# Another order for the first three chunks and their loads, and another split of the last outputs, in an eight-core hybrid decoder layer

**Profiler page.** The page is one execution under the profiler, slowest core; times in us unless marked ns, Lnnn a source line. Parts: engine busy times, 40 slices in busy tenths (PEclk is TensorE's granted clock), DMA queues, the critical chain, the costliest instruction groups (busy, mean ns, idle before and its releaser), DMA issues.

```text
span 662.9 us, 12671 instructions; the slowest of 8 cores (659.4 to 662.9 us)
## 1 busy us (share of the span) xinstructions
PE 579.2 (87%) x3266; PEld 276.0 (42%) x3266; DVE 372.9 (56%) x1134; ACT 355.2 (54%) x830; POOL 372.8 (56%) x502
## 2 busy tenths in 40 slices
PE   0169877999999999999999999999989999999965
PEld 0123433544444444444444444444444444444432
DVE  1036633866766555655565667655565556566635
ACT  2234146663546666666656565656666665655342
POOL 2136163555656666766666565656666666666640
PEclk9999898999999999999999999999999999999998
DMA  8999999535545555554445545455554443443334
GB/s 136 194 314 209 197 187 193 141 96 115 126 112 144 142 145 143 105 145 133 133 127 142 134 127 137 120 136 144 144 134 123 126 134 91 110 112 84 85 104 158
DMA packets 112013, 92.53 MB, mean 140 GB/s; under 512 B 89800, under 2 KB 95304, under 8 KB 111944
## 3 DMA queue, kind: packets, MB, share of 16 engines
q1 hardware_dynamic: 103928, 79.15, 43.9%
q0 software_dynamic: 8016, 12.58, 12.8%
HBM read 65.76 MB, written 16.78 MB: 125 GB/s over the span
## 4 chain that ended last, share of the span: by engine, by line
POOL 37%; DMA 17%; PE 16%; DVE 13%; issue 12%; ACT 2%; POOLq 1%; DVEq 1%; SPq 0%; ACTq 0%
DMA qkT<-qk 12%; POOL xb L342 7%; POOL qk L317 5%; DVE tmpz L980 5%; POOL qk L316 5%; POOL vln L308 5%; DMA stage<-w_ada 5%; POOL lnr L300 4%; POOL gnr L324 4%; DVE lnst L885 3%; PE pr L413 3%; PE pq L481 2%; PE p L413 2%; POOL rstd L292 2%; PE pq L413 2%
## 5 line engine op out<-in xcount | busy, mean ns | idle before, releaser
L413 PE MATMUL pr<-w_in_sb,hT 128*128 128x512 bf16 x760 | 174.9, 380 | 0.0
L725 ACT ACTIVATE vh<-pr,lnb,lnr 128x128 f32<-128x128 f32 x120 | 45.2, 458 | 186.7 <-POOL lnb L302 186.7
L413 PE MATMUL p<-w_in_sb,hT 128*128 128x512 bf16 x520 | 123.5, 381 | 0.2 <-ACT vh L725 0.2
L413 PE MATMUL pq<-w_in_sb,hT 128*128 128x512 bf16 x512 | 117.6, 382 | 1.9 <-DVE tmpz L980 1.8
L413 PEld LDWEIGHTS pr<-w_in_sb,hT 128*128 128x128 bf16 x760 | 73.8, 98 | 90.1 <-issue 4.6
L474 PE MATMUL pq<-w_out_sb,yT 128*128 128x512 bf16 x480 | 108.5, 379 | 0.0
L297 POOL TENSOR_TENSOR lnr<-lnmv,eps 128x4 f32<-128x4 f32 x32 | 6.4, 199 | 177.3 <-DVE lnmv L889 177.3
L971 DVE TENSOR_SCALAR zra<-zss 128x1 f32<-128x1 f32 x32 | 6.8, 213 | 165.3 <-ACT junk L759 165.3
L704 ACT ACTIVATE hT<-hT,shT,gsT 128x128 bf16<-128x128 bf16 x200 | 79.6, 493 | 0.0
L413 PEld LDWEIGHTS pq<-w_in_sb,hT 128*128 128x128 bf16 x512 | 48.5, 98 | 57.6 <-issue 4.5
L474 PEld LDWEIGHTS pq<-w_out_sb,yT 128*128 128x128 bf16 x480 | 47.0, 98 | 56.6
(11 more groups left out here) (136 smaller groups left out, 798.2 us busy)
## 6 DMA issues: line engine op xcount, KB each, us to landing
xf<-x SPq DMA_DIRECT2D x32, 512.0 KB, 4.0
xb<-x SPq DMA_DIRECT2D x32, 512.0 KB, 3.3
out<-xb SPq DMA_DIRECT2D x32, 512.0 KB, 2.7
w_in_sb<-w_in POOLq DMA_DIRECT2D x10, 512.0 KB, 28.3
stage<-w_ada POOLq DMA_DIRECT2D x8, 512.0 KB, 13.4
stage<-w_ada POOLq DMA_DIRECT2D x2, 1024.0 KB, 52.0
xb<-w_in SPq DMA_DIRECT2D x3, 512.0 KB, 11.8
gp<-w_in SPq DMA_DIRECT2D x2, 512.0 KB, 15.1
```

What stands on the lines that cost most here:

```text
L413: ins = e.matmul(ps, lhsT=hT[c % 3][:, k, :], rhs=w_in[:, k, col0:col0 + 512], start=(k == 0), stop=(k == 7))
L725: ins = e.activation(out=vh[:, qs], in_=b_gv(c)[:, qs], func=AF.Identity, scale=lnr[c % 2][:, q:q + 1], bias=lnb[c % 2][:, q:q + 1])
```

**Starting point.**

- time, median of 3 runs (lowest, highest): 667.33 us (664.33, 736.08)
- profiled execution, time / span of its slowest core: 664.64 us / 662.9 us
- spans of the eight cores: 659.4 to 662.9 us
- mean granted TensorE clock of a core, share of full: 0.986 to 0.995
- busy, share of the span: TensorE / its weight loads / VectorE / ScalarE / GpSimd: 87% / 42% / 56% / 54% / 56%
- TensorE busy in 60 to 120 us of the span: 48.5 of 60 us
- TensorE busy in 630 to 660 us: 19.6 of 30 us
- DMA engines' busy share in 60 to 120 us: 0.99 to 1.12

**Computes.**

```python
mod = jnp.einsum('bd,de->be', jax.nn.silu(c), w_ada) + b_ada
shift, scale, gate = jnp.split(mod, 3, axis=-1)
h = rmsnorm(x, g_pre) * (1.0 + scale[:, None, :]) + shift[:, None, :]
proj = jnp.einsum('bsd,de->bse', h, w_in)                       # 1024 -> 7 x 512
gu, gv, gg, rq, rk, rv, rg = jnp.split(proj, PROJ_SPLITS, axis=-1)
# gMLP, per chunk of 128 positions and group of 128 columns:
#   (gu * (tril(w_s) @ group_layernorm(gv) + b_s)) * silu(gg)
# retention, 4 heads of 128, per chunk: q, k rotary;
#   o = (q k^T * decay) v + decayed q @ state;  state = gamma^128 * state + k^T (decayed v)
#   group_layernorm(o) * silu(rg)
y = jnp.concatenate([y_gmlp, y_ret], axis=-1)
y = rmsnorm(jnp.einsum('bsm,md->bsd', y, w_out), g_post)
return x + gate[:, None, :] * y
```

**Patch.** The order of instructions of every engine is another for chunks 0 to 2; the loads of x for chunks 4 to 7 are issued after the `w_gg` and `w_gu` parts of the weights have landed; q|k of chunk 2 is transposed by TensorE and copied by ScalarE, where a DMA transpose was; the scores of chunk 0 have bank p7. At the end, outputs 28 to 31 have a pair of banks each (pr, pq, ps, pt), and the halves of outputs 28 and 30 stand on either side of `o_(31)` and of the transposition of y 31. The arithmetic is the same.

```diff
         pq = es.enter_context(nc.psum_tensor("pq", [128, D], F32))
         pr = es.enter_context(nc.psum_tensor("pr", [128, D], F32))
-        p4, p5, p6, p7 = [es.enter_context(nc.psum_tensor(f"p{i}", [128, 512], F32)) for i in range(4, 8)]
+        ps = es.enter_context(nc.psum_tensor("ps", [128, D], F32))
+        pt = es.enter_context(nc.psum_tensor("pt", [128, D], F32))
...
         pq0, pq1, p2, p3 = pq[:, 0:512], pq[:, 512:1024], pr[:, 0:512], pr[:, 512:1024]
-        p4, p5, p6, p7 = p4[:], p5[:], p6[:], p7[:]
+        p4, p5, p6, p7 = ps[:, 0:512], ps[:, 512:1024], pt[:, 0:512], pt[:, 512:1024]
         b_qk = lambda c: (pr[:], pq[:], pr[:])[c] if c < N0 else pq[:]
+        b_sc = lambda g: p7 if g == 0 else p3
...
-        b_z = lambda c: pr[:] if c in (G - 4, G - 2) else pq[:]
+        b_z = lambda c: {G - 4: pr[:], G - 2: ps[:], G - 1: pt[:]}.get(c, pq[:])
...
-            if g < 2:
+            if g < 3:
                 e.wait_ge(s_["act_qkT"], g + 1)
             elif g == G - 1:
-                e.wait_ge(s_["act_qkT"], 3)
+                e.wait_ge(s_["act_qkT"], 4)
             else:
-                e.wait_ge(d_["qkT"], 16 * (g - 1))
+                e.wait_ge(d_["qkT"], 16 * (g - 2))
...
-        b_yT = lambda c: p5 if c == 0 else p4
+        b_yT = lambda c: {0: p5, G - 1: p6}.get(c, p4)
...
             load(wsTf[:], wsT_d[:, :], "c1")
             load(lngB[:], lng_d[:, :], "c2")
             front(3)
+            e.wait_ge(s_["dve_s4"], 3)
+            load(s4b[:], s4[1:2, :], "s4")
+
+            e.wait_ge(d_["w_gg"], 32)
             front(4)
             front(5)
-            front(6)
-            front(7)
-            e.wait_ge(s_["dve_s4"], 3)
-            load(s4b[:], s4[1:2, :], "s4")
-            e.wait_ge(d_["w_gg"], 32)
+            e.wait_ge(d_["w_gu"], 32)
             for k in range(4):
-                if k == 2:
-                    qk_transpose(2)
                 if k >= 2:
                     e.wait_ge(s_["act_wo"], k - 1)
                 load(wo_stage[k % 2][:], wout_d[(4 + k) * 128:(5 + k) * 128, :], f"wo{k % 2}")
+                if k >= 2:
+                    front(4 + k)
             load(xb[0][:], x_d[0:128, :], "xb0")
             for s in range(N0, G + LO + 1):
                 if XT <= s + 2 < G:
...
             e.dma_start(out=w_out[:, 0:4, :], in_=wout_d[0:512, :].rearrange("(k p) c -> p k c", p=128)).then_inc(d_["w_o"], 16)
             rs(3)
-            rs(4)
             e.wait_ge(d_["c2"], 16)
             rot(0)
-            rs(5)
             rot(1)
             lnr_(0)
-            rot(2)
             gnr_(0)
             ln(0)
             lnr_(1)
+            lnr_(2)
             ln(1)
-            lnr_(2)
+            gnr_(1)
+            rot(2)
             yr(0)
-            gnr_(1)
+            ln(2)
+            rs(4)
             yr(1)
-            ln(2)
+            rs(5)
             for s in range(N0, G + LO + 1):
                 g, c = s - 1, s - LO
                 if s < G:
...
             def qk_transpose(g):
                 e.wait_ge(s_["pool_rot"], g + 1)
                 for h in range(8):
-                    ins = e.transpose(p3.bitcast(BF16)[:, h * 128:(h + 1) * 128], qk[g % 2][:, h * 128:(h + 1) * 128], identb[:])
+                    ins = e.transpose(b_sc(g).bitcast(BF16)[:, h * 128:(h + 1) * 128], qk[g % 2][:, h * 128:(h + 1) * 128], identb[:])
                 ins.then_inc(s_["pe_qkT"], 1)
             def scores(g):
...
                 for h in range(4):
                     hs = slice(h * 128, (h + 1) * 128)
-                    ins = e.matmul(p3[:, hs], lhsT=qkT[:, 512 + h * 128:512 + (h + 1) * 128], rhs=qkT[:, hs], start=True, stop=True)
+                    ins = e.matmul(b_sc(g)[:, hs], lhsT=qkT[:, 512 + h * 128:512 + (h + 1) * 128], rhs=qkT[:, hs], start=True, stop=True)
                 ins.then_inc(s_["pe_sc"], 1)
...
                     ins = e.transpose(b_yT(c).bitcast(BF16)[:, k * 128:(k + 1) * 128], y[c % 2][:, k * 128:(k + 1) * 128], identb[:])
                 ins.then_inc(s_["pe_yT"], 1)
+            def out_half(c, half):
+                for k in range(8):
+                    ins = e.matmul(b_z(c)[:, half * 512:(half + 1) * 512], lhsT=yT[c % 3][:, k * 128:(k + 1) * 128],
+                                   rhs=w_out[:, k, half * 512:(half + 1) * 512], start=(k == 0), stop=(k == 7))
+                ins.then_inc(s_["pe_z"], 1)
+
             def out(c):
                 wait_yT(e, c)
-                for half in range(2):
-                    for k in range(8):
-                        ins = e.matmul(b_z(c)[:, half * 512:(half + 1) * 512], lhsT=yT[c % 3][:, k * 128:(k + 1) * 128],
-                                       rhs=w_out[:, k, half * 512:(half + 1) * 512], start=(k == 0), stop=(k == 7))
-                    ins.then_inc(s_["pe_z"], 1)
+                out_half(c, 0)
+                out_half(c, 1)
             def first_q0k0(k):
                 e.wait_ge(d_[f"wq{k}"], 16)
...
             project(b_v(0), 0, O_RV, "pe_v")
             e.wait_ge(s_["dve_shgs"], 3)
             project(b_v(1), 1, O_RV, "pe_v")
-            e.wait_ge(s_["dve_rot"], 3)
...
             e.wait_ge(s_["dve_hT"], 3)
             kv(0)
             e.wait_ge(d_["w_gv"], 32)
+            e.wait_ge(s_["dve_rot"], 3)
...
             e.wait_ge(d_["w_rg"], 32)
             e.wait_ge(s_["dve_rot"], 2)
             project(b_rg(0), 0, O_RG, "pe_rg")
+            project(b_rg(1), 1, O_RG, "pe_rg")
             e.wait_ge(s_["act_on"], 1)
             o_(1)
-            project(b_rg(1), 1, O_RG, "pe_rg")
             e.wait_ge(s_["act_vh"], 1)
...
             project(b_gg(1), 1, O_GG, "pe_gg")
             e.wait_ge(s_["act_vh"], 3)
             project(b_gg(2), 2, O_GG, "pe_gg")
+            e.wait_ge(s_["dve_T"], 2)
+            x_transpose(3)
             e.wait_ge(d_["w_gu"], 32)
...
             mix(0)
             e.wait_ge(s_["act_rg"], 2)
             project(b_u(1), 1, O_GU, "pe_u")
-            e.wait_ge(s_["dve_T"], 2)
-            x_transpose(3)
             mix(1)
             e.wait_ge(s_["act_rg"], 3)
...
             y_transpose(0)
             e.wait_ge(s_["dve_yg"], 1)
             mix(2)
+            e.wait_ge(s_["dve_yg"], 2)
+            qk_transpose(2)
             e.wait_ge(s_["dve_hT"], 4)
...
                                            start=(k == 0 and j == 0), stop=(k == 7 and j == 7))
                     ins.then_inc(s_["pe_gate"], 1)
-            e.wait_ge(s_["dve_msk"], G)
+            e.wait_ge(s_["act_rg"], G)
+            wait_yT(e, G - 4)
+            out_half(G - 4, 0)
             e.wait_ge(s_["act_on"], G - 1)
             o_(G - 1)
-            e.wait_ge(s_["act_rg"], G)
-            out(G - 4)
+            out_half(G - 4, 1)
             e.wait_ge(s_["dve_zt"], G - 4)
             out(G - 3)
+            wait_yT(e, G - 2)
             e.wait_ge(s_["dve_T"], n_state(G - 1))
+            out_half(G - 2, 0)
             y_transpose(G - 1)
-            e.wait_ge(s_["dve_zt"], G - 3)
-            out(G - 2)
-            e.wait_ge(s_["dve_zt"], G - 2)
+            e.wait_ge(s_["dve_ug"], G)
+            out_half(G - 2, 1)
             out(G - 1)
         @block.scalar
...
                 ins.then_inc(s_["act_hT"], 1)
             def qkT_(g):
-                e.wait_ge(s_["pe_qkT"], min(g, 2) + 1)
+                e.wait_ge(s_["pe_qkT"], min(g, 3) + 1)
                 if g >= 1:
                     e.wait_ge(s_["pe_o"], g)
-                e.activation(out=qkT[:], in_=p3.bitcast(BF16), func=AF.Copy).then_inc(s_["act_qkT"], 1)
+                e.activation(out=qkT[:], in_=b_sc(g).bitcast(BF16), func=AF.Copy).then_inc(s_["act_qkT"], 1)
...
             hT_half(1)
             hT_half(2)
             sq(3)
-            sq(4)
             xs(3)
-            xs(4)
-            sq(5)
             qkT_(0)
             s_bf(0)
             qkT_(1)
             vh_(0)
             on(0)
+            rg(0)
             vh_(1)
+            rg(1)
+            sq(4)
             vh_(2)
-            rg(0)
-            rg(1)
-            on(1)
-            s_bf(1)
             rg(2)
             gg(0)
             gg(1)
             gg(2)
+            on(1)
+            hT_half(3)
+            s_bf(1)
+            yT_(0)
+            qkT_(2)
+            yT_(1)
+            xs(4)
+            sq(5)
             wo(0)
-            hT_half(3)
             wo(1)
-            yT_(0)
-            yT_(1)
             for s in range(N0, G):
                 g, c = s - 1, s - LO
                 if s + 2 < G:
...
                     z(c)
                 if s % 4 == 3 and s // 4 + 1 < G // 4:
                     table(s // 4 + 1)
+            z(G - 4)
             on(G - 1)
-            z(G - 4)
+            z(G - 3)
             yT_(G - 1)
-            z(G - 3)
             z(G - 2)
             z(G - 1)
...
-                e.tensor_tensor(out=h4(msT[:]), in0=h4(p3), in1=h4(cmask4[:]),
```

(30 more changed lines are left out.)

**After the run.** Change in run time: -0.33%.

The changed kernel takes 663.64 us (median of 19 runs, 661.85 to 666.73); the kernel before, in 19 runs, 665.98 us. The ratio is 0.9967 with a 95% interval of 0.9956 to 0.9978: faster, clear of noise, but by 2.3 us where 12 were forecast. Some runs, most of them of the kernel before, fall in a slower state (682.81 and 736.08 us among its 19), and every ratio leaves these out. The profiled execution of the changed kernel took 664.68 us, the span of its slowest core 663.0, and its cores 657.4 to 663.0.

The account below looks back on a forecast made before the run. The prediction took TensorE as nearly always busy in the loop, so gains could come only from the first 130 us and last 30. 8 at the start plus 4 at the end, off 664.6, gave about 653 us, range 647 to 660.

Parts of the forecast that it names:

- Most of these 10.2 us go; chunk 3's first projection starts 9 to 12 us earlier: Start: most of TensorE's waits of 4.0, 3.6 and 2.6 us go; that projection, at 114.41 us before, starts 9 to 12 earlier.
- Some is given back; I count 8 us net: Start: later x of chunk 6, squared ahead of vh of chunk 3, gives back part of 9 to 12 us; 8 net.
- can move by less: Start: vh of chunk 3, at 120.81 us before, can move by less than chunk 3's first projection; no size given.
- The last tmpz starts 4 to 5 us earlier; I count 4: End: last outputs no longer wait for banks, so the last tmpz, at 657.18 us, starts 4 to 5 earlier; 4 counted.
- The loop hardly touches it: Loop: TensorE is nearly always busy and the change hardly touches it, so no gain or loss was counted there.
- The other side: Over 2% faster, chance 0.44: late x of chunks 4 to 6 costs nothing, start gives 11 us, end 5, for 648.

**Why the prediction was wrong.**

Forecast were 653 us, in a range of 647 to 660, from 8 us at the start and 4 at the end off the profiled 664.6; measured were 663.64 us against 665.98, 2.3 us. In the traces (means of eight cores) the start brought 2.3 us, the end 1.6, and the loop between them, for which the forecast had nothing, took 1.9 back. The main cause is that the change asks for x of chunk 6 too late: with that load alone issued earlier the kernel took 660.51 us. The second is that the end is set by a chain of VectorE and GpSimd and not by TensorE: with only that chain's order altered (GpSimd's root of output 28 ahead of its product for y of chunk 31, VectorE's means of outputs 30 and 31 ahead of the residual before) it took 660.93 us, with both edits 657.92, and with two more loads issued behind a DMA transposition instead of ahead of it 654.83.

- **"Most of these 10.2 us go; chunk 3's first projection starts 9 to 12 us earlier": right.** It starts 10.3 us earlier (104.10 against 114.41 us), and TensorE's waits of 4.0 and 3.6 us on ScalarE and of 2.6 us on VectorE's rotation are gone.
- **"Some is given back; I count 8 us net": the step that failed, by its size.** The mechanism was named: x of chunk 6 is asked for only after ScalarE has cast a first part of `w_out`, and its squares stand ahead of vh of chunk 3 in ScalarE's program (vh is the normalisation for whose bank TensorE's next projections wait). The forecast gave it 1 to 4 us of 9 to 12. Given back were 6.7 of 9.0: chunk 2's scores begin 9.0 us earlier than before, chunk 3's 2.3 (means of eight cores). The late load alone is 3.5 of the 6.7: with it issued earlier, chunk 3's scores begin 5.8 us earlier than before, and with two loads behind the transposition of q|k 7.3; what takes the last 1.7 stays open. Both numbers for a better count were in the trace of before: x loads from 40 to 150 us took 8.9 us to land (median), and the w_out load that waits for the same cast was issued at 107.70 us. That makes 116.6 us for the squares (107.7 + 8.9), which take 1.2, and 117.8 for vh, against 120.81 before. It measured 117.93 and 118.98. The forecast said "can move by less" and put no number there.
- **What it cost, by removal.** With the load earlier, vh moved from 118.98 to 112.05 us and the 5.2 us wait of TensorE went; the time fell by 3.1 us. Part of the rest turned into a new wait, of 1.6 to 3.9 us on the eight cores, on the DMA transposition of chunk 3's q|k, which lay behind loads: 3.7 to 6.0 us from issue to landing, 3.1 to 3.4 with two loads moved behind it.
- **"The last tmpz starts 4 to 5 us earlier; I count 4": wrong.** tmpz is VectorE's first step on an output; the last one starts 2.0 us earlier behind the last scores, and from the last scores to the end it is 1.6 us less (29.26 us before, 27.70 after). The forecast followed TensorE, and that part was right: its last output begins 13.0 us behind the last scores where it was 18.1. But it counted TensorE's gain as the end's. Behind it VectorE and GpSimd do four outputs one after the other, 3.3 to 3.7 us apart, and the first can't begin before GpSimd has passed the product for y of chunk 31. The end part alone, put into the kernel before, took 664.10 us against 665.37. With the chain's order altered it was 25.37 us from the last scores to the end: the forecast 4 us (29.26 - 25.37 = 3.9), for an edit that the change doesn't have.
- **"The loop hardly touches it": 1.9 us longer.** From chunk 3's scores to the last, the mean is 500.96 us before, 502.85 after, and 501.95 to 503.73 in the five experiments: all six are longer than before. After, 0.8 us goes from chunk 3 to 5 and 1.1 from chunk 17 on. The kernel with the end part alone, too, loses 0.85 from chunk 17 on, so the new start isn't needed for a loss of that size there. With one execution of each, the cause stays open.
- **The other side.** The rival forecast held that the late x would cost nothing and put the kernel at 648 us; the opposite error was the real one. With all three edits (the load, the end's order, the two loads behind the transposition) the kernel took 654.83 us, 1.8 above the forecast. In its trace chunk 3's scores begin 7.3 us earlier than before, the end takes 3.9 us less and the loop 1.3 more. So gains near 8 and 4 us could be had, but only with edits that the change lacks.

**What to carry to other kernels.**

When a change starts an engine earlier, list every load that the next stage reads, with its new issue time plus the landing time that the trace shows for that stretch, and compare it with the new need, not with the old. An engine that works through its program in order turns a prefetch operation that stands early there into a barrier for all that follows: here ScalarE stood for 6.85 us at the squares of chunk 6, with vh of chunk 3 behind them. At the end of a kernel, follow the chain behind the last output before counting a gain of the engine that makes it.

**What the runs showed of the hardware.**

- A 128x1 power on GpSimd took 0.55 us alone, and 1.44 to 1.45 us in three cases when it began 0.18 us into VectorE's residual of 1.23 us, an addition of two SBUF tiles; it ended 0.4 us after the residual (the kernel with the chain's order altered at the end). Beside a VectorE product with one input in PSUM, begun 0.19 us before it in the same kernel, it took 0.56. The Trainium skill, "SBUF — State Buffer", section "Who interferes with whom", says that a VectorE instruction with two SBUF inputs contends with a GpSimd instruction that reads SBUF. The trace agrees: 1.45 against 0.55 us.
- A DMA transposition of one 128x1024 bf16 tile landed 3.7 to 6.0 us after its issue on the eight cores (4.7 on the mean) with x and residual loads issued on the same queue in the ten us before it, and 3.1 to 3.4 us (3.2) with two of them, 512 KB each, issued behind it. The Trainium skill, "DMA: Bandwidth & Descriptors", section "Two DMAs through the same engine are not ordered", says that within one queue of one DMA engine descriptors start in order. The pair of runs agrees, with 1.5 us between the means, though it doesn't show the order by itself.
